# Mixture of experts: results go back to their tokens as rounded part and remainder, half the hidden transposes when an expert has at most 128 tokens, and the first gated product ahead of a weight split

## The edit

The scatter now takes fp32r operands: ScalarE writes `out_hi`, VectorE writes the remainder `out_lo`, and TensorE runs two fp32r matmuls for each bank in place of one in float32, waiting for single remainders and no longer for all four copies. The transposes of the hidden tile for slots 129 to 256 are made only in the branch for more than 128 tokens. In the first turn of each expert VectorE splits one unit, makes the gated product, and then splits the next, where it split both before. `out_hi` lies over new space, `y` is no longer used for it.

```diff
-        slot_out = y
+        out_lo = sb("out_lo", [P, TILES, D], F32R)
-        def expert_turn_pe(x_of, j):
+        def expert_turn_pe(x_of, j, second):
...
             for k in range(2):
-                for tile in range(TILES):
+                for tile in range(TILES if second else 1):
                     last = pe.transpose(banks[2][:, k * SEQ + tile * P:k * SEQ + (tile + 1) * P],
                                         hidden[:, tile, k * P:(k + 1) * P], ident[:, :])
...
         def scatter_pe(x_of, second):
-            pe.wait_ge(out_made, 4 * (x_of + 1))
             pe.wait_ge(from_made, x_of + 1)
             for tile in range(TILES):
                 cut = slice(tile * P, (tile + 1) * P)
                 for half in range(2):
                     wide = slice(half * N, (half + 1) * N)
                     bank = banks[4 + 2 * tile + half]
-                    if second:
-                        pe.matmul(bank[:, :], from_slot[:, 1, cut], slot_out[:, 1, wide], start=True, stop=False)
-                    pe.matmul(bank[:, :], from_slot[:, 0, cut], slot_out[:, 0, wide],
-                              start=not second, stop=True).then_inc(scattered, 1)
+                    parts = [(slot, part) for slot in ((1, 0) if second else (0,)) for part in (out_hi, out_lo)]
+                    if tile == 0:
+                        pe.wait_ge(out_lo_made, 4 * x_of + (half + 3 if second else half + 1))
+                    elif half == 0:
+                        pe.wait_ge(out_lo_made, 4 * x_of + 4)
+                    for i, (slot, part) in enumerate(parts):
+                        last = pe.matmul(bank[:, :], from_slot[:, slot, cut], part[:, slot, wide],
+                                         start=i == 0, stop=i == len(parts) - 1)
+                    last.then_inc(scattered, 1)
...
+        def out_dve(x_of):
+
+            for tile in range(TILES):
+                for half in range(2):
+                    wide = slice(half * N, (half + 1) * N)
+                    dve.wait_ge(out_hi_made, 4 * x_of + 2 * tile + half + 1)
+                    dve.tensor_tensor(out_lo[:, tile, wide], banks[4 + 2 * tile + half][:, :], out_hi[:, tile, wide].bitcast(F32),
+                                      ALU.subtract).then_inc(out_lo_made, 1)
...
-                    split_lo(n0 + (3 * j + 4 if j else 5))
+                    split_lo(n0 + 3 * j + 4)
                     for tile in range(TILES):
                         dve.wait_ge(silu_made, 2 * at + tile + 1)
                         dve.tensor_tensor(hidden[:, tile, :], banks[tile][:, FF_CHUNK:N], silu_a[:, tile, :],
                                           ALU.mult).then_inc(hidden_made, 1)
                     if j:
                         split_lo(n0 + 3 * j + 5)
-                    elif x_of:
-                        sum_dve(x_of - 1)
+                    else:
+                        split_lo(n0 + 5)
+                        if x_of:
+                            sum_dve(x_of - 1)
...
                 split_lo(n0 + FF_UNITS + 3)
+                out_dve(x_of)
             sum_dve(EXPERTS - 1)
```

More of the change, by code:

```diff
@@ L215, in build @@
         x = sb("x", [P, TILES, D])
-        y = sb("y", [P, TILES, D])
+        with ExitStack() as before_experts:
+            y = sb("y", [P, TILES, D], F32, before_experts)
+        out_hi = sb("out_hi", [P, TILES, D], F32R)
         xt_hi = sb("xt_hi", [P, KT, SEQ], F32R)
@@ L314, in build @@
         to_slot = sb("to_slot", [P, TILES, SEQ], F32R)
-        from_slot = sb("from_slot", [P, TILES, SEQ])
+        from_slot = sb("from_slot", [P, TILES, SEQ], F32R)
         slot_iota = sb("slot_iota", [P, SEQ])
@@ L362, in build @@
         slots_turned, from_made = sem("slots_turned"), sem("from_made")
-        out_made, scattered, summed = sem("out_made"), sem("scattered"), sem("summed")
+        out_hi_made, out_lo_made, scattered, summed = sem("out_hi_made"), sem("out_lo_made"), sem("scattered"), sem("summed")
         def row_bank(row):
@@ L932, in expert_pe @@
                     expert_down_pe(x_of, j - 1, second)
-                expert_turn_pe(x_of, j)
+                expert_turn_pe(x_of, j, second)
                 if j == 1:
@@ L1309, in experts_act @@
                     for half in range(2):
-                        act.activation(slot_out[:, tile, half * N:(half + 1) * N], banks[4 + 2 * tile + half][:, :],
-                                       ACT.Copy).then_inc(out_made, 1)
+                        act.activation(out_hi[:, tile, half * N:(half + 1) * N], banks[4 + 2 * tile + half][:, :],
+                                       ACT.Copy).then_inc(out_hi_made, 1)
         def scalar_engine():
```

## The program it belongs to

```python
def moe_swiglu(h, router_w, w1, w3, w2):
    logits = (h @ router_w).astype(jnp.float32)
    top_v, top_i = lax.top_k(logits, TOP_K)
    probs = jax.nn.softmax(top_v, axis=-1)
    gates = jnp.sum(jax.nn.one_hot(top_i, N_EXPERTS, dtype=jnp.float32) * probs[..., None], axis=-2)
    gates = gates.astype(h.dtype)
    y = jnp.zeros_like(h)
    for e in range(N_EXPERTS):
        y = y + gates[..., e:e + 1] * swiglu_2(h, w1[e], w3[e], w2[e])
    return y
```

## Where the time went without the edit

| | before |
|---|---|
| median of 3 runs | 2579.18 us (2578.51 to 2581.46) |
| profiled execution, its own time | 2584.06 us |
| its span in the profile | 2582.8 us |
| TensorE matmuls busy | 2402.0 us (93%) |
| VectorE busy | 1869.2 us (72%) |
| ScalarE busy | 1423.2 us (55%) |
| ended-last chain: TensorE, VectorE, ScalarE, DMA | 72%, 15%, 7%, 4% |

### Its profile

How to read it: one execution, slowest core, us unless ns; L and a number is a source line. 1 busy time by engine, 2 the same in 40 slices (tenths; PEclk the granted TensorE clock), 3 DMA queues, 4 the chain that set the end, 5 groups by cost and what they waited for, 6 DMA issues and landing times.

```text
span 2582.8 us, 28361 instructions
## 1 busy us (share of the span) xinstructions
PE 2402.0 (93%) x11606; PEld 1998.4 (77%) x11606; DVE 1869.2 (72%) x1850; ACT 1423.2 (55%) x1440; POOL 88.0 (3%) x100
## 2 busy tenths in 40 slices
PE   7998998998998998899798998969999999999997
PEld 6887776886886886788686888868787787787875
DVE  6766756676666665676675446669889898898987
ACT  5444653433443662434464435547777777777775
POOL 0000400000000210000100001000000000000000
PEclk9999998998999999899899999979999999999999
DMA  8754335665664443765234553339898898888994
GB/s 355 289 215 156 131 131 218 268 263 195 268 263 148 168 138 123 277 276 219 95 130 163 194 182 125 120 131 339 325 340 323 318 346 318 328 326 324 338 327 182
DMA packets 82977, 605.17 MB, mean 234 GB/s; under 512 B 9344, under 2 KB 9504, under 8 KB 13072
## 3 DMA queue, kind: packets, MB, share of 16 engines
q1 hardware_dynamic: 79488, 591.50, 62.0%
q0 software_dynamic: 3344, 11.58, 1.4%
HBM read 602.00 MB, written 1.05 MB: 233 GB/s over the span
## 4 chain that ended last, share of the span: by engine, by line
PE 72%; DVE 15%; ACT 7%; DMA 4%; issue 2%; POOL 0%; SPq 0%; DVEq 0%; ACTq 0%; POOLq 0%
PE bank L420 22%; PE bank L422 22%; PE bank L421 22%; DVE w_lo L1367 6%; ACT w_hi L1006 4%; DMA raw<-in_moe_up 3%; PE bank L893 1%; PE bank L467 1%; PE bank L541 1%; PE bank L500 1%; PE bank L683 1%; DVE xt_lo L1417 1%; ACT y L1310 1%; PE bank L867 1%; DVE hidden L1891 0%
## 5 line engine op out<-in xcount | busy, mean ns | idle before, releaser
L1367 DVE TENSOR_TENSOR w_lo<-raw,w_hi 128x2048 fp32r<-128x2048 f32 x515 | 1177.7, 2294 | 375.4 <-ACT w_hi L1006 373.0
L1006 ACT ACTIVATE w_hi<-raw 128x2048 fp32r<-128x2048 f32 x515 | 981.2, 1912 | 259.5 <-PE bank L422 233.8
L420 PE MATMUL bank<-w_hi,xt_hi 128*128 128x512 f32 x1744 | 700.4, 402 | 40.3 <-DVE w_lo L1367 33.4
L421 PE MATMUL bank<-w_lo,xt_hi 128*128 128x512 f32 x1744 | 687.1, 394 | 0.0
L422 PE MATMUL bank<-w_hi,xt_lo 128*128 128x512 f32 x1744 | 686.7, 394 | 0.0
L420 PEld LDWEIGHTS bank<-w_hi,xt_hi 128*128 128x128 f32 x1744 | 333.4, 191 | 109.5 <-issue 39.7
L422 PEld LDWEIGHTS bank<-w_hi,xt_lo 128*128 128x128 f32 x1744 | 332.1, 190 | 72.0
L421 PEld LDWEIGHTS bank<-w_lo,xt_hi 128*128 128x128 f32 x1744 | 333.0, 191 | 65.5
L420 PE MATMUL bank<-w_hi,ht_hi 128*128 128x512 f32 x792 | 309.2, 390 | 18.9 <-DVE ht_lo L1898 11.4
L422 PE MATMUL bank<-w_hi,ht_lo 128*128 128x512 f32 x792 | 308.7, 390 | 0.0
L421 PE MATMUL bank<-w_lo,ht_hi 128*128 128x512 f32 x792 | 308.2, 389 | 0.0
(11 more groups left out here) (323 smaller groups left out, 2385.3 us busy)
## 6 DMA issues: line engine op xcount, KB each, us to landing
raw<-in_moe_up SPq DMA_DIRECT2D x176, 1024.0 KB, 6.7
raw<-in_ffn_up SPq DMA_DIRECT2D x88, 1024.0 KB, 8.3
raw<-in_moe_down SPq DMA_DIRECT2D x88, 1024.0 KB, 6.9
raw<-in_mix_in SPq DMA_DIRECT2D x60, 1024.0 KB, 4.9
ada_w<-in_ada SPq DMA_DIRECT2D x32, 1536.0 KB, 6.4
raw<-in_ffn_down SPq DMA_DIRECT2D x44, 1024.0 KB, 6.3
raw<-in_dense_up SPq DMA_DIRECT2D x22, 1024.0 KB, 4.9
raw<-in_mix_out SPq DMA_DIRECT2D x16, 1024.0 KB, 4.9
```

What stands on the lines that cost most here:

```text
L420: pe.matmul(dst, hi_l, hi_r, start=start, stop=False, skip_group_check=skip)
L421: pe.matmul(dst, hi_l, lo_r, start=False, stop=False, skip_group_check=skip)
L1006: act.activation(hi_unit(n), raw_unit(n), ACT.Copy).then_inc(hi_made, 1)
L1367: dve.tensor_tensor(lo_unit(n), raw_unit(n), hi_unit(n).bitcast(F32), ALU.subtract).then_inc(lo_made, 1)
```

## Timing with the edit

The kernel needs nearly the same time, 0.42% less.

The changed kernel takes 2571.84 us (median of 8 runs, 2568.39 to 2577.36); the kernel before, run beside it, took 2580.88 us (8 runs, 2578.51 to 2585.46). The ratio is 0.9958, 95% interval 0.9949 to 0.9966: faster by 0.42%, about 10.8 us of the 2580.88. The profiled execution took 2571.55 us and its span is 2570.2 us.

What follows compares the result with a forecast made beforehand. TensorE was taken to bound an ordinary turn, with DMA engines busy at 0.98. About 16 us from transposes, 2 at changes of expert and some 2 behind the last made 20, less DMA waits 18: 2561 us, range 2554 to 2571.

Steps and rivals of the forecast that it cites:

- the 0.3 us: At each of 7 changes of expert: gain left after VectorE's chain takes back most of the earlier start; 2 us in all.
- the slower case: Subtractions hold up splits, 2.7 us for each of 8 experts, saturated DMA engines return nothing: 2597 us; chance of slower 0.02.

## Afterwards

### Why the prediction was right in direction and too high in size

The forecast was 2561 us, 18 us off, and the change took about 10.8 us off (2571.84 us against 2580.88, ratio 0.9958, interval 0.9949 to 0.9966). The forecast started from a kernel of 2579.18 us; on that base the ratio gives 2568.3 us, inside the range of 2554 to 2571 us, though the median as measured lies just outside it. **The main cause of the gain is the halved transposes**: with them alone the kernel took 2569.07 us against 2582.69 (0.9947, interval 0.9933 to 0.9960), and with all the rest of the change but not them 2580.87 us (0.9994, interval 0.9985 to 1.0003).

- *TensorE bounds an ordinary turn, and two transposes of 0.11 us each leave it.* Right: undisturbed turns went from 8.63 to 8.42 us.
- *The DMA engines can hardly follow a turn of 8.4 us, so a quarter is lost where turns follow closely; in all the transposes bring 16 us.* The size was near, 13.6 us alone, but the reason held only in part. The load stream by itself keeps up: with TensorE's branches left out and the loads whole, plain turns (no gather, no slots to build) took 8.42 us at a DMA share of 0.95, and the kernel took 2556.85 us. What was lost was something else. First, the turn in which VectorE also builds the next expert's slots (the fourth of an expert) stayed at 8.69 us, as VectorE has no gap in it; only the last expert, which has no next one, takes 8.4 us there. Second, with the branches units came late at irregular places: 23 us of ScalarE's waits in the changed kernel against 19.8 before, but 4.7 and 2.7 us once TensorE had no branches, and none with halved loads. Third, the 16 us held 3.1 us for the 14 turns around the changes of expert (14 times 0.22), where the transposes give nothing, as the next step shows.
- *At a change of expert VectorE's chain takes back what the scatter and the earlier gated product give; 0.3 us stay, and the transposes save there in full.* The chain and the 0.3 us were right: without branches the two turns around a change went from 23.85 to 23.51 us. But this is the whole gain there, transposes included, since VectorE's chain takes back theirs as well. And with branches the two turns summed over the seven changes to 1.6 us more than before. That is the step that failed: of 5 us forecast for the changes (3.1 and 2) 2.4 us came without branches and none with them. The forecast had taken the place in front of the first transposes as free, but the scatter and the short wait behind it had also hidden a fetch of code behind a branch. With the scatter 1.8 us shorter and the gated product earlier, TensorE waited 8.0 us in all for issue in the expert stage against 1.2 us before. After two of these waits (1.89 and 2.01 us) its granted clock stood at half for 3.4 us, with matmuls 0.43 us apart and not 0.23, and the changes with them took 25.1 and 25.7 us, where the other five took 23.3 to 23.5. How much of this the new scatter and order are to blame for is not settled: with the transposes alone halved one change also took 25.8 us, with a stretch at half clock behind a wait of 2.46 us for VectorE.
- *The new subtractions fit in VectorE's idle time.* Right: 2.48 us, and the split behind them still waited 0.78 us for ScalarE. So the slower case did not come. (Its 2597 us doesn't come out of the terms given for it: 8 times 2.7 us on 2579.18 us makes 2600.8 us.)
- *Behind the last expert 2 us go.* It was 0.7 to 0.9 us. The scatter is shorter, but its two halves now wait for VectorE's remainders (1.5 and 0.5 us), about as long in all as it waited for ScalarE's copies before (2.15 us); the estimate counted the scatter as if nothing held its second half.

In sum: 13 us forecast for ordinary turns, against 11.5 us; about 5 us at the changes, against 1.6 us lost; 2 us in the tail, against 0.9 us.

That it takes branches and full loads together is shown for the cost: the changed kernel takes 2571.84 us with both, 2556.85 us without the branches and 2557.61 us with the loads halved. What the change is worth in each setting is less sharp. With the loads halved and the branches kept, the changed kernel took 2557.61 us and the kernel before 2574.81 us: the change is then worth 17.2 us, close to the 18 us forecast. Without branches and with whole loads it is worth 15.1 us. With both it is worth 10.8 us. The first two carry some 5 us of noise either way (estimate from the intervals of their ratios), so the order of the three is likely and not certain. The Trainium skill, page "Runtime: NRT & Kernel Launch", section "Instruction fetch mechanics", states that a taken branch to code outside the current window forces a DMA fetch before execution can go on. By that rule the trace agrees: without branches the code queue brought 30 packets in the stretch from 1745 to 2540 us of the kernel before and 29 of the changed kernel, with branches 44 and 46, and in that stretch the waits for issue vanished.

What stays open is how 14 to 17 packets of code, 0.23 to 0.27 MB beside 261 to 264 MB of weights, go with a median load that lands in 6.8 us and not in 4.9. One reading is that the code comes through one of the 16 DMA engines, whose part of each weight load is then late, and with it the load. It is argued, not shown, as the traces here don't tell packets by engine, and it doesn't suffice as it stands: in the kernel before the loads land late also where no code comes (a median of 7.1 us from 2095 to 2120 us, with no packet of code), so the lateness must at least be carried on from load to load. Whether the rest of the change costs something beside the transposes (2571.84 us with it, 2569.07 us without) isn't settled either: the two intervals overlap.

### What to carry to other kernels

When work in front of a wait is shortened, ask what else it was hiding: here a branch's code fetch, and behind two of those waits TensorE's clock fell. Sum the two stages around a change before you count a gain in one, since a chain on another engine can hand the time to the next. A stage without slack between three engines pays for rare events, so a branch that the data never takes is worth an experiment of its own: here leaving it out brought 11 us on the kernel before, as much as the change, and 15 us on the changed one.

### What the runs showed of the hardware that was not expected

- TensorE's branches in the expert stage (several for each of 8 experts) cost 11 us in the kernel before and 15 us in the changed one, though the former's trace shows just 1.2 us of waits for issue of 0.2 us or more. Of the 11 us, 3.0 lie in the first turn of all, where a stretch at half clock went too, and 6.6 in ordinary turns, together with earlier weight loads: 6.8 us to landing with branches, 4.9 without.
- With the loads halved and the branches kept, TensorE's longest wait for issue fell from 2.01 to 0.84 us. A packet of code itself took as long (median 0.95 us with full loads, 0.96 us with halved ones, by the DMA records of the two traces), so what shrank lies around its transfer; where, the traces don't show.
- Waits of TensorE of 1.89 and 2.01 us for issue were each followed by 3.4 us at half clock, and so were one of 2.28 us for issue and one of 2.46 us for VectorE in other kernels of this case. Waits of 1.65 us for issue and 1.99 us for VectorE in the changed kernel's trace, and one of 1.97 us for issue in another, were not: the length of the wait alone doesn't decide it.
- A DMA share of 0.98 in a turn of 8.6 us (375 GB/s) was not the most that the engines could do: without branches the same loads followed a turn of 8.4 us at a share of 0.95 (372 GB/s).
